# First loads of the dense stage reordered, and the first norm's scale and shift folded into the router and the first tokens

## What was changed

In the dense stage the first quarter of the transposed tokens is loaded from ScalarE's queue beside weight unit 0, the other three quarters next, and the parameters and gate weights move behind later units. Unit 0 is split in two halves between the token splits. GpSimd makes the identity first and its other constants after the tokens' remainders.

The first norm stores only (x - mean) / std; ScalarE and VectorE share that step. Scale and shift go into the router's weights and a bias row (GpSimd), and, for the first item, onto the gathered tokens (VectorE). `h` itself is scaled and shifted ahead of the expert loop, and its residual is added on TensorE after expert 0. The routing's small operations are reordered, `mask3` becomes `mask_b`, fewer `keep_busy` products are issued, and register loads move ahead of the item tables.

```diff
-PARAM_ROWS = dict(mqk=0, mo=8, fq=12, fk=16, gm=20, gf=28, cw=36, cb=68, ng=76, gate=80)
-N_PARAM = 81
+PARAM_ROWS = dict(mqk=0, mo=8, fq=12, fk=16, gm=20, gf=28, cw=36, cb=68, ng=76, l1g=80, l1b=88, gate=96)
+N_PARAM = 97
...
             load_units(0, 1, unit_in[0])
-            for b in range(2):
-                sp.dma_start(hT[:, 4 * b:4 * b + 4, :], xT[:, 4 * b:4 * b + 4, :]).then_inc(xT_in[b], 16)
+            sp.dma_start(hT[:, 2:KC, :], xT[:, 2:KC, :]).then_inc(xT_in[1], 16)
             load_units(1, 2, unit_in[1])
+            sp.dma_start(param[:, :], params).then_inc(par_in, 16)
             load_units(2, 4, unit_in[2])
+            sp.dma_start(wg, w_gate).then_inc(wg_in, 16)
             load_block(1)
             load_block(2)
...
-            pool.memset(ident[:, :], 0.0)
+            link(pool.memset(ident[:, :], 0.0))
+            pool.affine_select(out=ident[:, :], in_=ident[:, :], compare_op=ALU.not_equal, fill=1.0, base=0,
+                               pattern=[[-1, P]], channel_multiplier=1).then_inc(consts, 1)
+            pool.memset(upad[:, 0, 0:4], 0.0)
+            pool.memset(upad[:, 1, 0:4], 0.0).then_inc(pads, 1)
+
+            pool.wait_ge(x_lo_sb, 4)
+            pool.wait_ge(consts, 1)
             pool.memset(maskT[:, :], 0.0)
             pool.memset(maskS[:, :], 0.0)
...
-            pool.affine_select(out=ident[:, :], in_=ident[:, :], compare_op=ALU.not_equal, fill=1.0, base=0,
-                               pattern=[[-1, P]], channel_multiplier=1).then_inc(consts, 1)
...
-            for b in range(2):
-                pool.memset(upad[:, b, 0:4], 0.0)
             pool.memset(vm[:, :, :, M_D:M_D + 1], 1.0).then_inc(consts, 1)
 
 
             pool.wait_ge(y_sb, KC)
+            pool.wait_ge(wr_in, 16)
+            pool.wait_ge(par_in, 16)
+            link(pool.tensor_tensor(wr_parts, wr[:, :, :], l1b.unsqueeze(2).to_broadcast([P, KC, E]), ALU.mult))
+            pool.tensor_tensor(wr[:, :, :], wr[:, :, :], l1g.unsqueeze(2).to_broadcast([P, KC, E]), ALU.mult)
+            pool.memset(ones_f, 1.0)
+            for half in (4, 2):
+                link(pool.tensor_tensor(wr_parts[:, 0:half, :], wr_parts[:, 0:half, :], wr_parts[:, half:2 * half, :], ALU.add))
+            pool.tensor_tensor(wr_b, wr_parts[:, 0, :], wr_parts[:, 1, :], ALU.add).then_inc(wr_sb, 1)
             kw = dict(allow_small_or_imprecise_dtypes=True, channel_multiplier=0)
             pool.iota(iota_e, pattern=[[1, E]], base=0, **kw)
             pool.iota(iota_slot, pattern=[[1, SLOTS]], base=0, **kw)
+            pool.iota(iota_slot1, pattern=[[1, SLOTS]], base=1, **kw)
...
-                pe.wait_ge(lo_sb, k + 1)
+                if k == 0:
+                    pe.wait_ge(lo0_sb, 1)
+                else:
+                    pe.wait_ge(lo_sb, k + 1)
...
                     for c in range(KC):
                         if k == 0 and c % 2 == 0:
                             pe.wait_ge(x_lo_sb, c // 2 + 1)
+                        if k == 0 and c == 4:
+                            pe.wait_ge(lo_sb, 1)
                         last = product(bank[BLOCK_BANK[n]][:, 0:T], [p[:, c, :] for p in w],
                                        (x_hi[:, c, :], x_lo[:, c, :]), c == 0, c == KC - 1)
...
-            def open_sums(tt):
-
-                for j in range(2):
-                    pe.matmul(bank[4 + 2 * tt + j][:, :], aident[:, :], h[:, tt, j * 512:(j + 1) * 512],
-                              start=True, stop=False, skip_group_check=True)
-
-            pe.wait_ge(wr_in, 16)
+            def add_residual():
+
+                pe.wait_ge(h1_sb, TT)
+                for tt in range(TT):
+                    for j in range(2):
+                        pe.matmul(bank[4 + 2 * tt + j][:, :], aident[:, :], h[:, tt, j * 512:(j + 1) * 512],
+                                  start=False, stop=False, skip_group_check=True)
+
             for tt in range(TT):
                 for g in range(2):
-                    pe.wait_ge(h1_sb, 2 * tt + g + 1)
+                    if tt == 1 and g == 0:
+                        pe.wait_ge(hat_dve, 1)
+                    else:
+                        pe.wait_ge(hat_act, 2 * tt + g + 1 - tt)
                     for c in range(4):
                         f = 4 * g + c
                         last = pe.transpose(bank[4 + 2 * tt + g][:, c * P:(c + 1) * P], h[:, tt, f * P:(f + 1) * P], ident[:, :])
                     last.then_inc(hT_ps, 1)
-                if tt == 1:
-                    keep_busy(12, 3)
+                pe.wait_ge(wr_sb, 1)
+                pe.matmul(bank[tt][:, 0:E], ones_f, wr_b, start=True, stop=False)
                 for c in range(KC):
                     if c % 4 == 0:
                         pe.wait_ge(hT_a, 2 * tt + c // 4 + 1)
 
                     last = pe.matmul(bank[tt][:, 0:E], hT[:, c, tt * P:(tt + 1) * P], wr[:, c, :],
-                                     start=(c == 0), stop=(c == KC - 1))
+                                     start=False, stop=(c == KC - 1))
                 last.then_inc(lg_ps, 1)
-                if tt == 0:
-                    open_sums(0)
-                    keep_busy(26, 7)
-
-            open_sums(1)
-            keep_busy(6, 2)
+
+            pe.wait_ge(ownerT_sb, 1)
+            pe.wait_ge(ydn_sb, 1)
+            for tt in range(TT):
+                for j in range(2):
+                    pe.matmul(bank[4 + 2 * tt + j][:, :], ownerT[0:64, tt, :], ydn_hi[0:64, :], start=True, stop=False,
+                              skip_group_check=True)
+            keep_busy(10, 3)
...
             for tt in range(TT):
                 pe.wait_ge(mask_sb, tt + 1)
-                pe.matmul(bank[2][0:96, 2 * E:2 * E + 1], mask3[:, tt, :, :].rearrange("p g e -> p (g e)"), ones_b[:, 0:1],
-                          start=(tt == 0), stop=(tt == TT - 1)).then_inc(cnt_ps, 1)
-            pe.matmul(bank[2][:, 0:E], below[:, :], mask3[:, 0, 0, :], start=True, stop=True)
-            pe.matmul(bank[2][:, E:2 * E], ones_b[:, :], mask3[:, 0, 0, :], start=True, stop=False)
...
-            keep_busy(12, 0)
+                for g in range(3):
+                    pe.matmul(bank[2][E * g:E * (g + 1), 2 * E:2 * E + 1], mask_b[:, tt, :], ones_b[:, 0:1],
+                              start=(tt == 0), stop=(tt == TT - 1))
+            pe.matmul(bank[2][:, 0:E], below[:, :], mask_b[:, 0, :], start=True, stop=True)
+            pe.matmul(bank[2][:, E:2 * E], ones_b[:, :], mask_b[:, 0, :], start=True, stop=False)
+            pe.matmul(bank[2][:, E:2 * E], below[:, :], mask_b[:, 1, :], start=False, stop=True).then_inc(cnt_ps, 1)
+            keep_busy(6, 0)
...
-            pe.matmul(bank[0][:, 0:E], nbB[:, :], start_w[:, :], start=True, stop=True).then_inc(end_ps, 1)
-            keep_busy(3, 2)
+            pe.matmul(bank[1][:, 2 * E:3 * E], nbB[:, :], start_w[:, :], start=True, stop=True).then_inc(end_ps, 1)
+            keep_busy(3, 0)
...
-            pe.wait_ge(gpg_sb, 1)
-            for tt in range(TT):
...
+            def turn_gates():
+
+                pe.wait_ge(gpg_sb, 1)
+                for tt in range(TT):
...
+
+                return pe.value_load(items_end[0:1, bass.ds(e + 1, 1)], min_val=1, max_val=MAX_ITEMS)
+
+            turn_gates()
             pe.wait_ge(tables, 1)
-            pe.wait_ge(bias3_in, 12 * 16)
-            n = pe.value_load(items_end[0:1, E:E + 1], min_val=E, max_val=MAX_ITEMS)
-
-            pe.wait_ge(gpgT_sb, 1)
...
-            def expert(e, step, tail_parts=1):
-
-                begin, end = (pe.value_load(items_end[0:1, bass.ds(e + k, 1)], min_val=k, max_val=MAX_ITEMS) for k in range(2))
+            end = load_end(0)
+            item_tables()
+
+            def expert(e, step, begin=None, end=None, tail_parts=1):
+
+                if begin is None:
+                    begin = pe.value_load(items_end[0:1, bass.ds(e, 1)], min_val=0, max_val=MAX_ITEMS)
+                if end is None:
+                    end = load_end(e)
                 with pe.Fori(begin, end) as i:
...
-            with pe.Fori(0, E // RING) as t:
+                return end
+
+            expert(0, 0, 0, end)
+            add_residual()
+            for step in range(1, RING):
+                end = expert(step, step, end)
+            with pe.Fori(1, E // RING) as t:
+                end = None
                 for step in range(RING):
-                    expert(t * RING + step, step)
+                    end = expert(t * RING + step, step, end)
+            end = None
             for e in range(E - E % RING, E):
-                expert(e, RING + e, TAIL_PARTS if e == E - 1 else 1)
-            scatter_last(n + 1)
+                end = expert(e, RING + e, end, tail_parts=TAIL_PARTS if e == E - 1 else 1)
+            scatter_last(end + 1)
...
-            sc.dma_start(param[:, :], params).then_inc(par_in, 16)
-            sc.dma_start(wg, w_gate).then_inc(wg_in, 16)
-
-            split_high(0)
-            for g in range(4):
```

(185 more changed lines are left out.)

8 lines of the change are left out of this document (removed).

## The program it belongs to

```python
def layer_norm(x, g, b):
    mu = jnp.mean(x, -1, keepdims=True)
    var = jnp.mean(jnp.square(x - mu), -1, keepdims=True)
    return (x - mu) * lax.rsqrt(var + LN_EPS) * g + b

def moe_ffn(h, w_router, b_router, w_gu, b_gu, w_dn, b_dn):
    logits = xt @ w_router + b_router
    top_v, top_e = lax.top_k(logits, TOP_K)          # 4 of 32
    gate = jax.nn.softmax(top_v, axis=-1)
    ...                                              # tokens grouped by expert
    gu = xb @ w_gu[e] + b_gu[e]
    x_glu, x_lin = jnp.split(gu, 2, axis=-1)
    ...
    act = x_glu * jax.nn.sigmoid(SWIGLU_ALPHA * x_glu) * (x_lin + 1.0)
    y = act @ w_dn[e] + b_dn[e]                      # times the gate, summed per token

mix = hybrid_mixer(h, ...)
h = layer_norm(DN_ALPHA * h + mix, ln1_g, ln1_b)
ffn = moe_ffn(h, ...)
h = layer_norm(DN_ALPHA * h + ffn, ln2_g, ln2_b)
```

## The kernel as it stood

| what | value |
|---|---|
| time, median of 3 (lowest to highest) | 1146.19 us (1145.17 to 1146.56) |
| profiled execution: time, span | 1146.12 us, 1143.9 us |
| busy: TensorE, VectorE, ScalarE, GpSimd | 972.7, 406.9, 267.5, 17.0 us |
| chain of waits: DMA, TensorE, VectorE, ScalarE | 65%, 30%, 3%, 1% |
| 0 to 5 us: TensorE, VectorE, ScalarE, GpSimd busy | 1.95, 0.00, 1.28, 4.05 us |
| 5 to 10 us, the same | 3.20, 3.14, 2.85, 4.64 us |
| 150 to 200 us: TensorE busy, DMA share, granted clock | 50.00 us, 0.70, 1.00 |
| 200 to 1100 us: TensorE busy, DMA share, granted clock | 754.39 us, 0.99, 0.92 |

### One profiled run, no edit

One profiled execution on the slowest core, in us unless ns is written; L12 is line 12 of the kernel. 1 busy time (PEld: TensorE's weight loads), 2 busy tenths in 40 slices (PEclk: granted clock), 3 DMA queues, 4 the chain that ended last, 5 costly groups with the idle time before them and its releaser, 6 DMA issues.

```text
span 1143.9 us, 20294 instructions
## 1 busy us (share of the span) xinstructions
PE 972.7 (85%) x8113; PEld 507.8 (44%) x8114; DVE 406.9 (36%) x997; ACT 267.5 (23%) x417; POOL 17.0 (1%) x44
## 2 busy tenths in 40 slices
PE   8999999996679989666969969696995999969974
PEld 8899999742124434111414314141442443423431
DVE  6977777732113323111313213131331332312324
ACT  6634364311112212011212212121221222211211
POOL 4000000000000000000000000000000000000000
PEclk9999999998879989787989989798998999989987
DMA  9664267979998999999999999999999999999996
GB/s 352 270 242 148 75 275 291 391 308 425 436 429 349 439 425 437 431 432 433 429 438 425 438 425 437 430 433 433 429 438 424 439 424 438 430 432 433 430 422 258
DMA packets 22107, 442.36 MB, mean 387 GB/s; under 512 B 2752, under 2 KB 4288, under 8 KB 6592
## 3 DMA queue, kind: packets, MB, share of 16 engines
q1 hardware_dynamic: 21792, 441.54, 91.2%
q10 hardware_dynamic: 288, 0.43, 0.1%
HBM read 440.33 MB, written 1.05 MB: 386 GB/s over the span
## 4 chain that ended last, share of the span: by engine, by line
DMA 65%; PE 30%; DVE 3%; issue 1%; ACT 1%; SPq 0%; DVEq 0%
DMA ring<-in_w_gu 42%; DMA ring<-in_w_dn 23%; PE bank L918 7%; PE bank L603 5%; PE bank L956 4%; PE bank L604 4%; PE bank L605 4%; PE bank L850 1%; DVE split L1161 1%; PE bank L835 1%; PE bank L670 1%; DMA ring<-in_w_in 0%; PE bank L813 0%; PE bank L796 0%; PE bank L648 0%
## 5 line engine op out<-in xcount | busy, mean ns | idle before, releaser
L918 PE MATMUL bank<-ring,arena 128*32 128x512 f32 x3136 | 416.3, 669 | 127.3 <-DMA ring<-in_w_gu 125.8
L918 PEld LDWEIGHTS bank<-ring,arena 128*32 128x32 f32 x3136 | 139.8, 121 | 370.8 <-issue 190.9
L956 PE MATMUL bank<-ring,arena 128*32 128x512 f32 x1568 | 183.9, 599 | 24.8 <-DMA ring<-in_w_dn 24.7
L1505 DVE TENSOR_SCALAR arena<-bank 128x256 f32<-128x256 f32 x49 | 20.8, 424 | 449.0 <-PE bank L918 449.0
L1128 ACT ACTIVATE arena<-arena 128x256 f32<-128x256 f32 x49 | 20.5, 418 | 463.3 <-DVE arena L1505 463.3
L956 PEld LDWEIGHTS bank<-ring,arena 128*32 128x32 f32 x1568 | 66.6, 110 | 105.0 <-issue 80.1
L603 PE MATMUL bank<-split 128*128 128x256 f32 (+1 forms) x352 | 109.4, 311 | 3.2 <-DVE split L1168 1.8
L604 PE MATMUL bank<-split 128*128 128x256 f32 (+1 forms) x352 | 107.6, 306 | 0.0
L605 PE MATMUL bank<-split 128*128 128x256 f32 (+1 forms) x352 | 107.4, 305 | 0.0
L1161 DVE TENSOR_TENSOR split<-ring,split 128x1024 fp32r<-128x1024 f32 x58 | 71.5, 1233 | 25.1 <-ACT split L989 24.8
L1134 ACT ACTIVATE arena_split<-bank,arena 128x512 fp32r<-128x512 f32 x49 | 33.7, 687 | 199.2 <-PE bank L956 199.2
(11 more groups left out here) (264 smaller groups left out, 761.5 us busy)
## 6 DMA issues: line engine op xcount, KB each, us to landing
ring<-in_w_gu SPq DMA_DIRECT2D x61, 4096.0 KB, 28.9
ring<-in_w_dn SPq DMA_DIRECT2D x30, 4096.0 KB, 21.9
ring<-in_w_in SPq DMA_DIRECT2D x10, 2048.0 KB, 10.0
ring<-in_w_gu SPq DMA_DIRECT2D x4, 2048.0 KB, 9.6
ring<-in_w_branch SPq DMA_DIRECT2D x2, 2048.0 KB, 8.3
ring<-in_w_dn SPq DMA_DIRECT2D x2, 2048.0 KB, 9.1
ring<-in_w_gu SPq DMA_DIRECT2D x4, 1024.0 KB, 25.8
ring<-in_w_dn SPq DMA_DIRECT2D x4, 1024.0 KB, 25.4
```

The costliest lines, as they stand in the source:

```text
L918: last = pe.matmul(bank[0][SLOTS * q:SLOTS * (q + 1), :], xgT[:, c % 2, c // 2, :], piece(PIECES_E * step + k)[:, o:o + 512], start=(c == ...
L956: last = pe.matmul(bank[2][r:r + SLOTS, :], actT[:, f % 2, SLOTS * (f // 2):SLOTS * (f // 2 + 1)], piece(PIECES_E * step + GU_PIECES)[:, f ...
```

## Forecast, written ahead of the run

Bounds: TensorE's dense products to about 230 us, then expert weights (DMA busy 0.99 from 200 to 1100 us). Sum: 1146.2 - 1.9 (start) - 4.1 (norm, routing, expert 0) = 1140.2 us, range 1137.0 to 1144.0.

## Timing with the edit

Run time went down by 0.62%.

The changed kernel took 1139.15 us, median of 6 (1138.68 to 1141.21), against 1146.06 us before (6 runs): ratio 0.9938, 95% interval 0.9928 to 0.9949, or 6.9 us less. Its profiled execution took 1138.99 us, with a span of 1137.2 us.

A forecast was written before the change was run, and what follows sets the result against it.

The forecast's parts named there:

- the start: First loads to first product: 2.1 us less by tokens first and a halved piece, 0.2 us taken back, net 1.9 us.
- The weight stream's restart: At 235.92 us, 5.1 us after expert 0's first product; the stream gets all of the net 4.1 us.
- The norm: Norm up to the router's logits: the logits end about 3.0 us sooner.
- The forecast's own terms: Norm: sums ahead 1.4 us; scaling 1.27 gone, square root and shift 0.6 back; half of last 1.42; filler 0.7.
- The filler between transposes and logits: Filler products on TensorE between the norm's transposes and the logits: removing them saves 0.7 us.
- The routing's small steps: Routing after the logits: the mask copy and two slot operations give 0.5 us.
- The 5 us of scaling and shifting all of h: Scaling of the whole h, about 5 us, fits under the first expert's products.
- The issue gap ahead of expert 0: The 1.50 us of issue before expert 0 shrinks by some 0.9 us; the gathered tokens' affine step eats 0.3 us.
- TensorE's clock: Logits and first expert: named only as a risk, half pace with fewer filler products, up to 5 us more.
- The feared way to slower: Half pace on TensorE, late GpSimd constants and ScalarE's queue delaying the norm: about 1149 us; chance of slower 0.04.
- the forecast's rival: Part of the slower case, at VectorE's convolutions: GpSimd's late constants slow them by 2 to 3 us.

## Afterwards

### Why the prediction was right, and where it was not

The whole change was forecast at 1140.2 us, 6.0 us faster, and measured at 1139.15, 6.9 us faster. The sign and the total held. The total held in part by luck: the start was credited with 1.7 us that never came, and the stretch around expert 0 with 2.3 us too little. The weight stream's restart as the place where the gain counts, and the norm's and routing's steps, held by themselves.

**What made the kernel faster.** The norm and routing part brings expert 0 forward, and with it the restart of the weight stream. That stream then sets the end (DMA share 1.00 from 300 to 1100 us, before and after), and it restarts when expert 0's first half of gate/up products lets a ring piece go. In the kernel before that was at 235.92 us, with the DMA engines nearly idle from 228 us (DMA share 0.10, then 0.00); in the changed kernel it is at 228.93, 6.99 us sooner, and the span is 6.7 us shorter. With the norm and routing part alone the kernel took 1140.3 us against 1146.4, with the first loads alone 1146.25, ratio 1.0004 (0.9994 to 1.0015). So the norm and routing part is the cause. Over the kernels tried, the span follows the restart: 6.82 us sooner gave a span 6.3 us shorter, 3.53 us gave 3.3, 3.19 us gave 3.1; 0.87 us gave 0.1 and 0.35 us gave 0.6, so the rule holds to within 0.8 us.

**The start, forecast 1.9 us: wrong, about none.** It was said that the first product would come sooner by the time cut from the short chain ahead of it, and that the whole stage would shift. The first product did come 1.80 us sooner (7.68 in place of 9.48), but the norm began only 0.17 us sooner. That is less than the traces of three kernels with the old dense stage differ by: 211.17, 211.30 and 211.69 us. The failed step is "the stage shifts as a whole". First, ScalarE waits 2.86 us for the second weight block and starts on it at 17.69 in place of 17.99; the DMA engines are as busy in 5 to 10 us either way (share 1.03 and 1.04). The Trainium skill, "DMA: Bandwidth & Descriptors", section "Issuing engines are not separate DMA queues", says that transfers issued by several engines run on the same 16 DMA engines and save only issue time; the trace agrees: the second queue brought no more bytes, 392 GB/s in 5 to 10 us with the first tokens on ScalarE's queue against 417 before. Second, with that block loaded in quarters the first gate product came at 24.05 in place of 25.88, and still the norm began at 211.46. What shows is where the lead goes, between 55 us (1.07 us left) and 76 us (0.05 left), where that kernel's chain of waits holds TensorE's products; why they take just this much was not tried.

**The norm, forecast 3.0 us: right, 3.3 measured, with one term wrong.** The order of the sums gave 1.37 us at the second tile's variance; sharing the scaling with ScalarE, leaving scale and shift to the router's weights and dropping the filler in front gave 1.70 more at its transposes and 0.22 at the logit products. The forecast's own terms (1.4, 1.27 less 0.6, 0.7 and 0.7 us) add up to 3.5 us and not to 3.0. The filler between transposes and logits was put at 0.7 us; taking it out gave 0.22, as the logits wait for ScalarE's copies of the transposes too. The filler ahead of the transposes, which the forecast did not name, held them: in the kernel before it ran from 216.57 us, and they began only behind it, at 218.02.

**The routing's small steps, forecast 0.5 us: right, 0.56 at the gather and 0.03 at the item tables.** The 5 us of scaling and shifting all of h on VectorE did fit, as said: it ended at 231.74 us, and the next thing wanted of VectorE was at 232.59.

**The issue gap ahead of expert 0, forecast a net 0.6 us: too small, 1.50 measured.** I had taken 0.9 us for the register loads and charged 0.3 us for the affine step on the gathered tokens. With the register loads moved and expert 0 taken ahead of the loop, the kernel before came to its first expert product 1.57 us sooner, so nearly the whole gap goes. The two VectorE operations of the affine step ran beside the item tables on TensorE and ended at 225.17 us, just ahead of the first product at 225.23, so they held it for 0.2 us at most.

**TensorE's clock, put at nothing in the sum: 1.44 us.** From expert 0's first product to the restart it took 5.14 us before and 3.70 after. Before, the granted clock was 0.58 and 0.57 in 230 to 234 us, around a gap of 1.50 us in which TensorE stood idle; after, it was 1.00. I had named the clock only as a way to lose, through fewer filler products. The kernel before with nothing but 26 filler products in its idle gap took 3.70 us for the same products at a granted clock of 1.00; with the register loads and the loop's entry moved out of the gap it took 1143.4 us, ratio 0.9973 (0.9964 to 0.9983), and restarted 3.0 us sooner counted from the norm. The reverse is less clean: the changed kernel with its register loads put back restarted at 232.73, 3.8 us later, with the clock at 0.50, but there the clock had fallen over the item tables, ahead of the gap, behind the same work that left it at 1.00 in the changed kernel. So a closed gap saved the clock in every trace taken, but what sets off a fall is not shown. The Trainium skill, "TensorE: Matmul & The Clock Gate", section "What's actually happening", says that the array's default state is throttled and that activity releases it, with half rate as the low level. The traces agree as far as they go: the slow products follow idle or thin stretches, at 0.86 us for four weight loads and their products in place of 0.43. They also have thin stretches without a fall.

**The feared way to slower.** GpSimd's late constants did slow VectorE's first convolution by 2.24 us, as the forecast's rival had it, but that was over before anything at the end depended on it. Half pace for want of filler products did not show in the changed kernel (granted clock 1.00 from 216 to 238 us); with its register loads put back the clock did fall, to 0.50.

Right in total, then, with 1.7 us too much at the start, and 0.9 us (registers) and 1.4 us (clock) too little later; the norm was low by 0.3.

**What stays open.** The 6.99 us are split by rows of two traces; only the register loads with the loop's entry and the clock (3.0 us) were run by themselves; the order of the sums and the shared scaling were not. Each kernel has one trace, and executions of one kernel differ by 2 us and more (1138.68 to 1141.21 for the changed kernel), so how often the clock falls is not known. With the second block in quarters the kernel took 1141.43 us, more than the changed kernel; its trace, of its fastest execution, does not show why.

### What to carry to other kernels

A lead at the start of a long stage is worth something only if no later load or engine takes it: ask what the second transfer's arrival and the next bound engine allow before crediting it. Where a stream of transfers waits on a release, look for the last short serial stretch ahead of that release. There an idle gap of 1.5 us on TensorE cost twice its length here, since the products behind it ran at the low clock; reading loop bounds before the last real work was a cheap cure.

### What was not expected of the hardware

- The granted clock fell in all three traces in which TensorE's queue was left idle ahead of expert 0 (before, first loads alone, and the changed kernel with late register loads; lows 0.57, 0.50, 0.50) and in none of the five in which the gap was closed or filled (the changed kernel, the norm and routing alone, the second block in quarters, the register loads moved, the gap filled). In the changed kernel with late register loads it had fallen before the gap, over the item tables, while TensorE's work up to there was the changed kernel's.
- GpSimd's mask selections, moved behind the first tokens, ran beside VectorE's first convolution: its three operations took 3.76 us in place of 1.52. With the first loads alone it was the same, 3.77 us, and with the old order 1.52. With the second block in quarters, where the two overlap less, it was 2.96 us. In the changed kernel this hides for the most part behind the wait for the second block.
